# Retention decoder step: plain float32 reads of the sample states in four column groups, six state buffers, heads written out

## The diff under test

Each query is written once, in plain float32, into a strip of 32 stationary columns for each sequence. Four sequences form a quad; sequence b writes the 32 PSUM partitions from 32 * (b % 4), and both quads add into the same bank. The state is used as loaded, so `s_hi` and `s_lo` go, with the work of ScalarE and VectorE on them. The reads of a quad stand together, ahead of the update of its first sequence. Six state buffers are used instead of four. Since 8 is no multiple of 6, all heads are written out instead of looped.

```diff
-            def state(one, h, b):
-                if one.terms or one.c or b >= S_SLOTS:
-                    sp.wait_ge(s_out[b % S_SLOTS], (one.times(B // S_SLOTS) + b // S_SLOTS).times(16).v)
...
+            def state(i):
+                if i >= S_SLOTS:
+                    sp.wait_ge(s_out[i % S_SLOTS], 16 * (i // S_SLOTS))
+                sp.dma_start(s_slot(i), A["state"][i % B, i // B].rearrange("(t p) e -> p t e", p=P)).then_inc(s_in[i % S_SLOTS], 16)
...
-                def state_hi(b):
-                    nc.scalar.activation(s_hi[:, :, :], s_buf[:, b % S_SLOTS, :, :], ACT.Copy)\
-                        .then_inc(s_hi_done, 1)
...
-                def state_lo(b):
-                    tt(s_lo[:, :, :], s_buf[:, b % S_SLOTS, :, :], s_hi[:, :, :].bitcast(F32),
-                       ALU.subtract).then_inc(s_lo_done, 1)
...
+                def cross_of(quad):
+                    if quad == 0:
+                        pe.wait_ge(o_evac, (one + 1).v)
+                        pe.wait_ge(qs_done, (one + 1).v)
+                    for b in range(4 * quad, 4 * quad + 4):
+                        i = s_at.c + b
+                        pe.wait_ge(s_in[i % S_SLOTS], 16 * (i // S_SLOTS + 1))
+                    for d in range(2):
+                        for b in range(4 * quad, 4 * quad + 4):
+                            r = 32 * (b % 4)
+                            last = pe.matmul(ps[r:r + 32, CROSS_BANK, :], q_strip[:, d, 32 * b:32 * b + 32], s_slot(s_at.c + b)[:, d, :],
+                                             start=(quad == 0 and d == 0), stop=(quad == 1 and d == 1))
+                    last.then_inc(cross_read, 1)
+
                 def state(b):
-                    pe.wait_ge(s_lo_done, (s_at + b + 1).v)
+                    if b % 4 == 0:
+                        cross_of(b // 4)
                     if b == 0:
-                        pe.wait_ge(o_evac, (one + 1).v)
-                        pe.wait_ge(qlo_done, (one + 1).v)
                         pe.wait_ge(kmask_done, (one + 1).v)
-                    for d in range(2):
-                        for i, s_part in enumerate((s_hi, s_lo)):
-                            last = pe.matmul(ps[:, CROSS_BANK, :], q_masked[:, d * QMW + b * P:d * QMW + b * P + P], s_part[:, d, :],
-                                             start=(b == 0 and d == 0 and i == 0), stop=(b == B - 1 and d == 1 and i == 1))
-                    last.then_inc(state_read, 1)
...
-            with pe.Fori(0, RH - 1) as h:
-                head(Index(0).loop(1, h), False)
-            head(Index(RH - 1), True)
+            for h in range(RH):
+                head(Index(h), h == RH - 1)
```

More of the change, by code:

```diff
@@ L82 @@
 A_SEL, A_GATE_S, A_O_S = 14368, 14400, 14528
-ARENA = 15168
+A_QS, A_STATES2 = 14656, 15232
+ARENA = 17984
 A_HID = 0
@@ L93 @@
 DEPTH = len(A_PS)
-QMW = 1056
+QSW = 288
 V_BANKS = (2, 3, 6, 7, 0)
@@ L159, in leave @@
         self.at, self.k = at + (k + per * times), 0
-V_RET = 10
-S_SLOTS = 4
+S_SLOTS = 6
 BIAS = 4
@@ L183, in build @@
         arena = sb("arena", [P, ARENA])
-        s_hi, s_lo = sb("s_hi", [P, 2, DV], F32R), sb("s_lo", [P, 2, DV], F32R)
-        v_stack = sb("v_stack", [P, DV], F32R)
-        k_stack = sb("k_stack", [P, DK], F32R)
         k_masked = pr_hi[:, 4:8, :].rearrange("p k t -> p (k t)")[:, 0:B * DK].rearrange("p (b d) -> p b d", b=B)
-        q_masked = pr_lo[:, 4:8, :].rearrange("p k t -> p (k t)")[:, 0:2 * QMW]
+        stacks = pr_lo[:, 4:8, :].rearrange("p k t -> p (k t)")
+        v_stack, k_stack = stacks[:, 0:DV], stacks[:, DV:DV + DK]
         q_fac, neg_sink = sb("q_fac", [P, 80]), sb("neg_sink", [P, NG - G_SINK])
@@ L210, in build @@
         khi_done, kmask_done, vrep_mm, vhi_done, vlo_done = sem("khi_done"), sem("kmask_done"), sem("vrep_mm"), sem("vhi_done"), sem("vlo_done")
-        qhi_done, qlo_done, qm_zero = sem("qhi_done"), sem("qlo_done"), sem("qm_zero")
-        s_in, s_hi_done, s_lo_done = [sem(f"s_in{s}") for s in range(S_SLOTS)], sem("s_hi_done"), sem("s_lo_done")
+        qs_done, qs_zero, cross_read = sem("qs_done"), sem("qs_zero"), sem("cross_read")
+        s_in = [sem(f"s_in{s}") for s in range(S_SLOTS)]
         pst_out = sem("pst_out")
-        state_read, upd_done, s_new, s_out = sem("state_read"), sem("upd_done"), sem("s_new"), [sem(f"s_out{s}") for s in range(S_SLOTS)]
+        upd_done, s_new, s_out = sem("upd_done"), sem("s_new"), [sem(f"s_out{s}") for s in range(S_SLOTS)]
         cross_evac, so_done, gate_pre, gate_act, gate_kept = sem("cross_evac"), sem("so_done"), sem("gate_pre"), sem("gate_act"), sem("gate_kept")
@@ L253, in build @@
         ss_t = arena[0:32, A_SS:A_SS + 32]
-        s_buf = ar(A_STATES, S_SLOTS, 2, DV)
+        s_slot = lambda i: ar(A_STATES + 2 * DV * (i % S_SLOTS) if i % S_SLOTS < 4 else A_STATES2 + 2 * DV * (i % S_SLOTS - 4), 2, DV)
+        s_uses = lambda s: len(range(s, RH * B, S_SLOTS))
+        q_strip = ar(A_QS, 2, QSW)
         pst = ar(A_TMP, 2, DV)
-        cross = arena[0:64, A_CROSS:A_CROSS + DV]
+        cross = arena[:, A_CROSS:A_CROSS + DV]
         so_tok = arena[0:32, A_CROSS:A_CROSS + DV]
@@ L260, in build @@
         dec = arena[:, A_DEC:A_DEC + SEQ]
-        sel_h = arena[0:64, A_SEL:A_SEL + 32]
+        sel_h = arena[:, A_SEL:A_SEL + 32]
         gate_s, o_s = ar(A_GATE_S, 4, NS_TOK), ar(A_O_S, 4, NS_TOK)
@@ L291, in weights @@
                 sp.dma_start(w_raw[:, n.c % 2, :], src).then_inc(w_in[n.c % 2], 16)
-            def state(one, h, b):
-                if one.terms or one.c or b >= S_SLOTS:
-                    sp.wait_ge(s_out[b % S_SLOTS], (one.times(B // S_SLOTS) + b // S_SLOTS).times(16).v)
-                src = A["state"][b][bass.ds(h, 1)].rearrange("a (t p) e -> (a p) t e", p=P)
-                sp.dma_start(s_buf[:, b % S_SLOTS, :, :], src).then_inc(s_in[b % S_SLOTS], 16)
+            def state(i):
+                if i >= S_SLOTS:
+                    sp.wait_ge(s_out[i % S_SLOTS], 16 * (i // S_SLOTS))
+                sp.dma_start(s_slot(i), A["state"][i % B, i // B].rearrange("(t p) e -> p t e", p=P)).then_inc(s_in[i % S_SLOTS], 16)
             def head(one, h, last_head):
@@ L309, in head @@
                     for s in range(2):
[L310 to L314, removed]
+                        i = B * h + 2 * g + s + S_SLOTS
+                        if i < RH * B:
+                            state(i)
                         if s == 0:
@@ L325, in _ @@
                 if n - 4 in range(S_SLOTS):
-                    state(Index(0), 0, n - 4)
+                    state(n - 4)
                 weights(Index(n))
-            with sp.Fori(0, RH - 1) as h:
-                head(Index(0).loop(1, h), h, False)
-            head(Index(RH - 1), RH - 1, True)
+            for h in range(RH):
+                head(Index(h), h, h == RH - 1)
             n0 = N_FFN0 + 2
@@ L416, in _ @@
             gp.dma_start(dec, A["dec"][0]).then_inc(dec_in, 16)
-            nc.gpsimd.memset(q_masked.bitcast(F32), 0.0).then_inc(qm_zero, 1)
+            nc.gpsimd.memset(q_strip, 0.0).then_inc(qs_zero, 1)
             count = [0]
@@ L446, in _ @@
                     gp.wait_ge(s_new, B * h + b + 1)
-                    gp.dma_start(A["st_s"][b, h].rearrange("(t p) e -> p t e", p=P), s_buf[:, b % S_SLOTS, :, :])\
-                        .then_inc(s_out[b % S_SLOTS], 16)
+                    i = B * h + b
+                    gp.dma_start(A["st_s"][b, h].rearrange("(t p) e -> p t e", p=P), s_slot(i)).then_inc(s_out[i % S_SLOTS], 16)
                 if h == 0:
@@ L457, in _ @@
             for s in range(S_SLOTS):
-                gp.wait_ge(s_out[s], 16 * RH * B // S_SLOTS)
+                gp.wait_ge(s_out[s], 16 * s_uses(s))
             gp.dma_start(arena[:, A_COSA:A_COSA + 2 * T], A["rope_att"]).then_inc(table_in, 16)
@@ L528, in qk @@
                 act.wait_ge(qk_evac, (h.times(2) + 2).v)
-                act.wait_ge(qm_zero, 1)
-                for d in range(2):
-                    qv = q_masked[:, d * QMW:(d + 1) * QMW].rearrange("p (b c) -> p b c", c=132)
-                    last = nc.scalar.activation(qv[:, :, 0:TD], q_t[:, d, 0:NS_TOK].rearrange("p (b t) -> p b t", t=TD), ACT.Copy)
-                last.then_inc(qhi_done, 1)
+                act.wait_ge(qs_zero, 1)
+                nc.scalar.activation(q_strip.rearrange("p d (b c) -> p d b c", c=36)[:, :, :, 0:TD],
+                                     q_t[:, :, 0:NS_TOK].rearrange("p d (b t) -> p d b t", t=TD), ACT.Copy).then_inc(qs_done, 1)
                 for d in range(2):
@@ L558, in head @@
                 split_hi(act, n + 7)
-                def state_hi(b):
-                    act.wait_ge(s_in[b % S_SLOTS], (one.times(B // S_SLOTS) + (b // S_SLOTS + 1)).times(16).v)
-                    act.wait_ge(state_read, (s_at + (b + 1)).v)
-                    nc.scalar.activation(s_hi[:, :, :], s_buf[:, b % S_SLOTS, :, :], ACT.Copy)\
-                        .then_inc(s_hi_done, 1)
-                state_hi(0)
```

(30 more changed lines are left out.)

## What the kernel has to compute

```python
RET_HEADS, DEC_BATCH, DEC_SEQ = 4, 8, 4
cross = jnp.einsum('bihd,bhde->bihe', qc, s) * q_dec
s_new = s * c_dec + jnp.einsum('bjhd,bjhe->bhde', kc * k_dec, vc)
...
return out, s_fin        # all in float32
```

## The kernel as it stood

| | before |
|---|---|
| time, median of 3 | 1678.35 us (1675.66 to 1679.22) |
| the profiled execution: its own time | 1663.73 us |
| the profiled execution: span | 1661.6 us |
| TensorE matmul busy | 1609.9 us, 97% |
| VectorE busy | 854.9 us, 51% |
| ScalarE busy | 525.2 us, 32% |
| granted TensorE clock, mean | 0.985 |

### Its profile

How to read it: one execution, slowest core, us unless ns; L and a number is a source line. 1 busy time by engine, 2 the same in 40 slices (tenths; PEclk the granted TensorE clock), 3 DMA queues, 4 the chain that set the end, 5 groups by cost and what they waited for, 6 DMA issues and landing times.

```text
span 1661.6 us, 27416 instructions
## 1 busy us (share of the span) xinstructions
PE 1609.9 (97%) x11258; PEld 1479.2 (89%) x11258; DVE 854.9 (51%) x1058; ACT 525.2 (32%) x781; POOL 154.6 (9%) x147
## 2 busy tenths in 40 slices
PE   7999999999999899999999999988999999999997
PEld 7689879968987799999999999965599999999997
DVE  6557438436734774434333485557755443433342
ACT  4243144124315332212222243136723221222221
POOL 0000001001000150000000050222331000000001
PEclk9999999999999999999999999978999999999999
DMA  6246217224423442222322232100023222222222
GB/s 228 83 150 223 83 58 253 90 70 164 154 76 102 140 157 86 89 89 77 100 85 93 76 102 77 64 21 1 0 77 96 82 89 89 79 97 89 89 76 105
DMA packets 49681, 164.47 MB, mean 99 GB/s; under 512 B 5664, under 2 KB 5728, under 8 KB 49568
## 3 DMA queue, kind: packets, MB, share of 16 engines
q1 hardware_dynamic: 41472, 134.23, 25.5%
q0 software_dynamic: 7408, 26.78, 4.4%
q10 hardware_dynamic: 720, 2.26, 0.3%
HBM read 141.82 MB, written 23.46 MB: 99 GB/s over the span
## 4 chain that ended last, share of the span: by engine, by line
PE 86%; DVE 7%; ACT 3%; DMA 2%; issue 2%; POOL 0%; DVEq 0%; ACTq 0%; SPq 0%; POOLq 0%
PE ps L358 65%; PE ps L372 8%; PE ps L862 2%; PE ps L856 2%; DVE arena L1178 2%; PE ps L1136 1%; PE ps L1158 1%; PE ps L844 1%; DMA w_raw<-in_w 1%; PE ps L874 1%; DVE xg_lo L1184 1%; DMA out_st_s<-arena 1%; DVE s_lo L1178 1%; PE ps L1147 1%; DVE arena L1276 1%
## 5 line engine op out<-in xcount | busy, mean ns | idle before, releaser
L358 PE MATMUL ps<-xg_hi,w_hi 128*128 128x272 f32 x1728 | 360.6, 290 | 12.2 <-DVE xg_lo L1184 8.4
L358 PE MATMUL ps<-xg_hi,w_lo 128*128 128x272 f32 x1728 | 358.3, 289 | 0.0
L358 PE MATMUL ps<-xg_lo,w_hi 128*128 128x272 f32 x1728 | 357.1, 288 | 0.0
L341 ACT ACTIVATE w_hi<-w_raw 128x1024 fp32r<-128x1024 f32 x220 | 227.1, 1052 | 373.8 <-PE ps L358 218.9
L346 DVE TENSOR_TENSOR w_lo<-w_raw,w_hi 128x1024 fp32r<-128x1024 f32 x220 | 281.4, 1297 | 63.0 <-ACT w_hi L341 57.6
L358 PE MATMUL ps<-pr_hi,w_hi 128*128 128x272 f32 x1440 | 304.5, 291 | 7.1 <-DVE pr_lo L1178 3.7
L358 PE MATMUL ps<-pr_hi,w_lo 128*128 128x272 f32 x1440 | 301.4, 289 | 0.0
L358 PE MATMUL ps<-pr_lo,w_hi 128*128 128x272 f32 x1440 | 300.4, 288 | 0.0
L358 PEld LDWEIGHTS ps<-xg_hi,w_hi 128*128 128x128 f32 x1728 | 273.6, 189 | 21.6 <-DVE w_lo L346 8.0
L358 PEld LDWEIGHTS ps<-xg_lo,w_hi 128*128 128x128 f32 x1728 | 272.4, 189 | 0.0
L358 PEld LDWEIGHTS ps<-xg_hi,w_lo 128*128 128x128 f32 x1728 | 270.5, 189 | 0.0
(11 more groups left out here) (203 smaller groups left out, 1425.9 us busy)
## 6 DMA issues: line engine op xcount, KB each, us to landing
w_raw<-in_w SPq DMA_DIRECT2D x220, 512.0 KB, 3.6
arena<-in_state SPq DMA_DIRECT2D x32, 512.0 KB, 4.6
out_st_s<-arena POOLq DMA_DIRECT2D x32, 512.0 KB, 4.6
x<-in_x ACTq DMA_DIRECT2D x4, 544.0 KB, 6.4
out_y<-x POOLq DMA_DIRECT2D x8, 272.0 KB, 2.3
out_st_p<-arena SPq DMA_DIRECT2D x4, 512.0 KB, 2.8
arena<-in_dec POOLq DMA_DIRECT2D x4, 256.0 KB, 3.0
arena<-in_cache_v POOLq DMA_DIRECT2D x1, 1024.0 KB, 8.5
```

Of the source, the lines that this page charges most:

```text
L341: nc.scalar.activation(w_hi[:, n.c % 4, :], w_raw[:, n.c % 2, :], ACT.Copy).then_inc(w_hi_done, 1)
L358: last = pe.matmul(ps[:, 2 * bank_pair + s, 0:HT], w_of(w, k), xm[:, k, s * HT:(s + 1) * HT], start=(k == 0 and w == 0 and xi == 0), stop= ...
```

## On the chip

Faster: a run takes 1.1% less time than it did.

The changed kernel took 1662.31 us (median of 4, 1650.96 to 1662.77) against 1677.98 us before (median of 4, 1675.66 to 1679.22). The medians are 15.7 us or 0.9% apart. The ratio, which compares all the runs and not the two medians, is 0.9892 with a 95% interval of 0.9849 to 0.9935. All ratios here rest on the fast runs alone; the only slow one, 1762.29 us at a granted clock of 0.841 with the splits put back, is left out.

The account below looks back on a forecast made before the run. It took TensorE to bound the gate stage. Reads 1 us dearer, 3 to 8 us of relief and a possible wait of 0 to 2 us a head led to 1674 us as likeliest, range 1658 to 1702.

Parts of the forecast that it names:

- TensorE bounds the gate stage: Gate stage of a head: TensorE busy 35.32 of 35.40 us, so its own time for state reads and new waits count.
- 9 slots of 0.43 us for eight products: State reads: only the second instruction of a product overlaps the first of the next, giving 7.7 us a head.
- 3.4 us a head: State reads: the 16 plain products a head need this if four column groups run truly side by side.
- 1 us dearer than before: State reads in all: partly overlapped plain products, 7.7 us a head, against the removed float32r products, 7.4 us a head.
- 1674 us that it called likeliest: Whole kernel: likeliest time, with chances of 0.46 for faster, 0.22 for within 0.2% and 0.32 for slower.
- off the limit here: Splits of eight states a head on ScalarE and VectorE: removed work that does not limit the gate stage.
- 3 to 8 us together: Lighter ScalarE and VectorE and the written-out loop: estimated time given back, mostly short TensorE waits around the heads.
- a tie for the load of the last state: Third gate block: update, store and load take 11 us, about when TensorE needs the state; worth 0 to 2 us a head.
- its own bound for true overlap: State reads: four column groups truly side by side make all the reads 16 us cheaper than before.

## Afterwards

### Why the prediction was right in its direction and off in its size

The change reads the states as plain float32 in four column groups, leaves out their splits on ScalarE and VectorE, uses six state buffers instead of four, and writes the heads out. The measured gain of 15.7 us is the retention stage, which ends 15.1 us earlier in the trace (586.8 us instead of 601.9). The main cause is TensorE's own time for the reads, which fell from 7.4 to 3.8 us a head, 14.4 us in all; the written-out heads gave 5.1 us more, and new waits took about 5 us back. The gain of the reads rests wholly on the column groups: with the same products all in one group the stage ended 40.9 us later, and the kernel took 1697.8 us.

Going from the kernel before to the changed one by parts, the end of the stage moved like this: with only the heads written out 596.9 us (5.1 us); with the grouped reads and six buffers besides, but the splits still made, 593.9 us (3.0 us more); without the splits 586.8 us (7.1 us more). So 10.1 us came of the reads and the missing splits together. The six buffers were never tried without the grouped reads, so their share is open, and two traces of the kernel before differ by 1.4 us in this landmark.

- The prediction said that TensorE bounds the gate stage and that its own time counts. Right: the reads were 32 products and 7.4 us a head, and are now 2 x 1.92 = 3.8 us.
- It said that the second instruction of a product must start ahead of the first of the next, so only two matmuls would run together: 9 slots of 0.43 us for eight products, 7.7 us a head. This is the step that failed. Eight products took 1.92 us, little more than 4 slots, and with the order of the products swapped still 1.95 us. One group alone needs 6.98 us, so four groups are 3.6 times as fast. The prediction had nearly the right number, 3.4 us a head, as its bound and not as its likeliest case. It put the reads 1 us dearer than before where they were 14.4 us cheaper, and from there came most of the way from 1662 to the 1674 us that it called likeliest. The Trainium skill, "TensorE: Matmul & The Clock Gate", Part 3, Packing small matmuls, has 2.38 times for three column tiles of 32 columns and 512 elements; the trace agrees in kind, with 3.6 times for four.
- It called the splits "off the limit here", from VectorE's 30.39 busy us of 35.40. For the kernel before this holds: its TensorE waited for no split, and for 0.7 us with the heads written out. For the changed kernel it is wrong: with the splits put back, unread, the stage is 7.1 us longer. There TensorE needs four states at once and sooner, and the update of a state stands behind the splits on VectorE, and store, load and next read stand behind the update. With ScalarE's copies alone put back the stage was only 0.6 us longer.
- It gave the lighter engines and the written-out loop 3 to 8 us together. Too small: the loop alone is 5.1 us, or 6.5 against the second trace of the kernel before, and the changed kernel would be 7.1 us longer with the splits.
- It saw a tie for the load of the last state, 0 to 2 us a head. Right: 0.5 us in all in the changed kernel, but 5.5 us in all with the splits put back. The tie is won only because VectorE is lighter.
- It missed a new wait. The reads free 4 x 3.6 = 14.4 us of TensorE, but between the kernel with written-out heads and the changed one only 10.1 us arrive. The wait for VectorE to scale the gate out of its banks rose from 2.3 to 5.4 us between those two, as no read stands between two gate blocks any more. The first update behind each read takes 0.66 us instead of 0.47, eight times, 1.5 us; why was not tried. State loads add 0.5 us, and the 0.7 us for splits are gone. With the 5.1 us of the loop this adds up: 14.4 + 0.7 - 3.1 - 1.5 - 0.5 + 5.1 = 15.1 us.
- That the range of 1658 to 1702 us held the time was in part luck. It put the reads too dear and the relief too small, and the missed waits pulled the other way: with its own bound for true overlap, 16 us less, and its 3 to 8 us of relief, the prediction's terms give 1654 to 1659 us.

That the two profiled spans are equal (1661.6 and 1661.0 us) is no part of this: the attention stage took 264.5 us in one and 279.1 us in the other, at a different granted clock, and a second trace of the unchanged kernel had 276.9 us.

### What to carry to other kernels

Matmuls with few stationary columns, each writing its own 32 PSUM partitions, can be worth plain float32: here, with four groups running together, the eight plain products of four states took 1.92 us where four states in float32r took 3.7 us, in both orders of the products that were tried. Before calling an engine's work free because the engine is not the limit, follow what stands behind it, in the changed kernel and not only in the one before: here a state update, its store and the load into the same buffer. When work leaves TensorE, look at which wait it used to cover, and compare stages by landmarks rather than whole spans.

### What the runs showed of the hardware

- Four column groups in plain float32 with 512 moving columns ran four at a time: 16 instructions in 1.92 us, 6.98 us in one group.
- A return of the hardware loop left TensorE idle for 2.2 to 2.9 us in two traces of the kernel before, and lengthened the way to the next landmark by 2.4 to 4.5 us. After the second return, in both traces, TensorE then ran at a granted clock of 0.66 for 5 us (from 326 and from 325 us), which is a mix of the levels of 1.2 and 2.4 GHz; after the first return, with 2.4 us of idle time in the first trace, it stayed at 1.00. Which engine's return is the late one was not tried.
- The attention stage, which is the same in all these kernels, took between 264.5 and 279.1 us in eight traces, with 1550 matmuls in the shortest and in the longest. It follows the time that TensorE spent at the lower level of 1.2 GHz there, summed from the granted clock in windows of 2 us: 30.7 us in the stage of 264.5 us, 37.6 us in those of 267.8 and 267.9, 54.6 us in that of 275.5, 58.1 us in those of 276.9 and 277.0, and 64.8 us in the two of 279.1. Every trace has a first long stretch at that level, 18 to 24 us, and later a second, which took 8 us in the three shorter stages and 28 to 40 us in the others. In the changed kernel TensorE was busy for 17.75 of the 20 us before the first, at a granted clock of 1.00, and for 17.9 of the 22 us before the second, at 0.89. Why the second one is so uneven stays open.
- The runs of the kernel before ranged from 1663.09 to 1679.99 us. A gain of 15 us is about as large as that, and needs many runs or the landmarks.
